# A residual stream in blocks of 512 tokens, four first input transfers, and keys and values by column halves

**Profiler page.** How to read it: one execution, slowest core, us unless ns; L and a number is a source line. 1 busy time by engine, 2 the same in 40 slices (tenths; PEclk the granted TensorE clock), 3 DMA queues, 4 the chain that set the end, 5 groups by cost and what they waited for, 6 DMA issues and landing times.

```text
span 2586.5 us, 38407 instructions; the slowest of 8 cores (2577.8 to 2586.5 us)
## 1 busy us (share of the span) xinstructions
PE 2428.2 (94%) x14042; PEld 1183.5 (46%) x14042; DVE 1502.2 (58%) x1866; ACT 1367.8 (53%) x1975; POOL 507.2 (20%) x468
## 2 busy tenths in 40 slices
PE   1999999999999999998999999998899999999997
PEld 0444444444444444444476447643344444443443
DVE  0657575876677577755611561163887577747743
ACT  2444435553344434445799779978744355424432
POOL 1010001440144024302500130010143024203410
PEclk9999999999999999998999999999999999999999
DMA  8657454883575366535730220041343444356433
GB/s 175 143 92 149 67 98 73 124 126 113 121 116 110 115 118 115 107 113 105 93 48 2 46 34 1 2 95 21 58 74 72 153 87 75 99 139 138 74 107 132
DMA packets 72121, 241.09 MB, mean 93 GB/s; under 512 B 9088, under 2 KB 10624, under 8 KB 71424
## 3 DMA queue, kind: packets, MB, share of 16 engines
q0 software_dynamic: 43136, 147.34, 35.5%
q1 hardware_dynamic: 28800, 91.28, 11.0%
HBM read 371.24 MB, written 26.21 MB: 154 GB/s over the span
## 4 chain that ended last, share of the span: by engine, by line
PE 71%; ACT 9%; DVE 7%; issue 7%; DMA 6%; POOL 0%; SPq 0%; DVEq 0%; ACTq 0%; POOLq 0%
PE ps L769 36%; PE ps L699 22%; ACT ev L1027 7%; DVE ev L861 3%; PE ps L942 3%; DMA h<-x_in 2%; PE ps L1069 2%; PE ps L1061 2%; PE ps L594 2%; DMA wsl<-wds 1%; PE ps L972 1%; DMA ra<-modw 1%; DVE ra L660 1%; DVE h L666 1%; DMA ra<-rope 1%
## 5 line engine op out<-in xcount | busy, mean ns | idle before, releaser
L769 PE MATMUL ps<-u,wsl 128*128 128x512 bf16 x4608 | 1023.1, 380 | 28.7 <-DVE ev L861 24.6
L861 DVE SCALAR_TENSOR_TENSOR ev<-ps,par,ev 128x1023 f32<-128x1023 f32 (+1 forms) x528 | 663.7, 1278 | 208.2 <-ACT zb L855 119.3
L769 PEld LDWEIGHTS ps<-u,wsl 128*128 128x128 bf16 x4608 | 445.6, 98 | 579.7 <-issue 61.8
L699 PE MATMUL ps<-ra,wsl 128*128 128x512 bf16 x2880 | 649.5, 380 | 10.0 <-DMA wsl<-wds 9.9
L851 ACT ACTIVATE ev<-ps,par 128x1024 f32<-128x1024 f32 x264 | 293.7, 1113 | 298.2 <-PE ps L769 294.2
L699 PEld LDWEIGHTS ps<-ra,wsl 128*128 128x128 bf16 x2880 | 279.7, 98 | 351.4 <-issue 23.9
L866 POOL TENSOR_TENSOR ra<-ev 128x1024 bf16<-128x1024 f32 x120 | 286.2, 2385 | 384.1 <-DVE ev L861 322.2
L1027 ACT ACTIVATE ev<-ps 128x1024 bf16<-128x1024 f32 x336 | 319.7, 1022 | 10.7 <-PE ps L1061 4.8
L864 ACT ACTIVATE ev<-ev 128x1024 f32<-128x1024 f32 x132 | 139.2, 1056 | 186.7 <-DVE ev L861 186.2
L1069 PEld LDWEIGHTS ps<-ra,ev 128*128 128x128 bf16 x2560 | 168.4, 98 | 67.6 <-issue 2.1
L1069 PE MATMUL ps<-ra,ev 128*128 128x129 bf16 x2560 | 195.5, 220 | 0.9 <-ACT ev L1027 0.7
(11 more groups left out here) (114 smaller groups left out, 1808.8 us busy)
## 6 DMA issues: line engine op xcount, KB each, us to landing
wsl<-wup POOLq DMA_DIRECT2D x132, 512.0 KB, 5.9
wsl<-wds SPq DMA_DIRECT2D x84, 704.0 KB, 4.5
wsl<-win POOLq DMA_DIRECT2D x24, 768.0 KB, 9.0
wsl<-modw POOLq DMA_DIRECT2D x29, 512.0 KB, 6.5
h<-x_in SPq DMA_DIRECT2D x48, 256.0 KB, 10.2
h_out<-h SPq DMA_DIRECT2D x48, 256.0 KB, 5.5
wds<-wdn POOLq DMA_DIRECT2D x16, 704.0 KB, 13.0
ra<-modw POOLq DMA_DIRECT2D x19, 512.0 KB, 13.0
```

What stands on the lines that cost most here:

```text
L699: ins = e.matmul(psv(b), w3[:, k, :], rhs_fn(k, ct), start=(k == 0), stop=(k == nk - 1))
L769: ins = e.matmul(psv(T, ct * 512, 512), w3[:, kc, lo:lo + 128], ud[:, kc, ct * 512:(ct + 1) * 512], start=(kc == 0), stop=(kc == KC - 1))
L861: return e.scalar_tensor_tensor(out=dst, in0=src, scalar=fck(j, s, c), in1=dst, op0=ALU.mult, op1=ALU.add)
```

**Starting point.**

| what | value |
|---|---|
| time, median of 3 runs | 2587.76 us (2587.6 to 2588.33) |
| profiled execution, time | 2587.52 us |
| profiled execution, span of the slowest core | 2586.5 us |
| TensorE matmul busy | 2428.2 us, 94% |
| VectorE busy | 1502.2 us, 58% |
| ScalarE busy | 1367.8 us, 53% |
| TensorE on the chain that ended last | 71% |
| DMA on that chain | 6% |

**Computes.**

```python
u = rms_norm(h, g) * (1.0 + scale) + shift     # scale, shift, gate: silu(c) @ mod_w[i] + mod_b[i]
h = h + gate * rms_norm(f(u), g2)
# attention: qkv = u @ w_qkv; q, k = rms_norm(q), rms_norm(k), rotary on sample tokens
# sample queries see 512 cached keys and all 2048 sample keys, prompt queries their own 256 keys
```

**Modification.** h, x_in and h_out become six blocks of 512 tokens, each with its 8 feature chunks side by side, in SBUF and in HBM. S0's part of x_in comes in four transfers of four chunks (XP = 4) where it came in sixteen of one; the other units still load chunk by chunk. Keys and values are computed half by half: for each column half four value tiles, then both key heads, with the three weight tiles loaded ahead (KVCT). Two new functions, norm_stats and norm_apply, are not called (ST1 = False).

```diff
-    x_in = din("x_in", [128, KC, TT])
+    x_in = din("x_in", [128, 6, KC, 512])
...
-        h = h_t[:].rearrange("p (k t) -> p k t", k=KC)
+        h = h_t[:].rearrange("p (b k t) -> p b k t", b=6, k=KC)
...
         def load_x(ui, after=(), cts=(0, 1), q="sp"):
             for ct in cts:
-                for kc in range(KC):
-                    c0 = ui * 1024 + ct * 512
-                    P.dma(q, h[:, kc, c0:c0 + 512], x_in[:, kc, c0:c0 + 512], 262144,
-                          reads=list(after), writes=[("h", kc, 2 * ui + ct)])
+                hb = 2 * ui + ct
+                for kc in range(0, KC, XP):
+                    P.dma(q, h[:, hb, kc:kc + XP, :], x_in[:, hb, kc:kc + XP, :], 262144 * XP,
+                          reads=list(after), writes=[("h", k, hb) for k in range(kc, kc + XP)])
...
-        def v_gen(U):
-            wt = load_w(wv, KC * 256)
-            for tt in range(8):
+        def v_gen(U, half=None, wt=None):
+            wt = wt or load_w(wv, KC * 256)
+            for tt in (range(8) if half is None else range(4 * half, 4 * half + 4)):
...
-            if kv:
+            if kv and KVCT:
+                wt = load_w(wv, KC * 256)
+                wk = [load_w(wqk[hd], KC * 128) for hd in (8, 9)]
+                for ct in range(2):
+                    yield from v_gen(U, ct, wt)
+                    for x in range(2):
+                        qk_gen(U, wk[x], 8 + x, ct)
+                        yield
+            elif kv:
                 yield from v_gen(U)
-            for hd in ([8, 9] if kv else []) + (list(range(8)) if q else []):
+            for hd in ([8, 9] if kv and not KVCT else []) + (list(range(8)) if q else []):
```

More of the change, by code:

```diff
@@ L45 @@
 XD = ()
+XP = 4
+KVCT = True
+ST1 = False
 XL = 5
-PVG = ((0,1,2,3,4,5),(6,7))
+PVG = ((0, 1, 2, 3, 4, 5), (6, 7))
 SBY = "pe"
@@ L397, in build_program @@
     wds = nc.dram_tensor("wds", [2, 8, 128, NCF * 128], BF16, kind="Internal").ap() if SCR else None
-    h_out = dout("h_out", [128, KC, TT])
+    h_out = dout("h_out", [128, 6, KC, 512])
     k_out = dout("k_out", [128, 2, TP])
@@ L616, in norm_gen @@
                     if sq == "act":
-                        P.op("act", lambda e, s=s, kc=kc, hc=hc: e.activation(out=sqv(s), in_=h[:, kc, hc:hc + 512], func=AF.Square),
+                        P.op("act", lambda e, s=s, kc=kc, hc=hc: e.activation(out=sqv(s), in_=h[:, hc // 512, kc, :], func=AF.Square),
                              reads=[("h", kc, ht)], writes=[s], cost=c_act(512))
                     else:
-                        P.op(sq, lambda e, s=s, kc=kc, hc=hc: e.tensor_tensor(out=sqv(s), in0=h[:, kc, hc:hc + 512], in1=h[:, kc, hc:hc + 512], op=ALU.mult),
+                        P.op(sq, lambda e, s=s, kc=kc, hc=hc: e.tensor_tensor(out=sqv(s), in0=h[:, hc // 512, kc, :], in1=h[:, hc // 512, kc, :], op=ALU.mult),
                              reads=[("h", kc, ht)], writes=[s], cost=c_dve(512) if sq == "dve" else c_pool(512))
@@ L632, in norm_gen @@
                     P.op("dve", lambda e, kc=kc, t=t, hc=hc, rs=rs, tv=tv: e.tensor_tensor(
-                        out=tv(t), in0=h[:, kc, hc:hc + 512], in1=fbv(rs), op=ALU.mult),
+                        out=tv(t), in0=h[:, hc // 512, kc, :], in1=fbv(rs), op=ALU.mult),
                         reads=[("h", kc, ht), rs], writes=[t], cost=c_dve(512))
@@ L644, in norm_gen, with norm_stats, norm_apply @@
                             reads=rk, writes=[UK(ct, alt)[kc]], cost=c_dve2(512))
+                    if kc % 2:
+                        yield
+        def norm_stats(U, out):
+            for ct in range(2):
+                ht = 2 * U.ui + ct
+                ss = Tile(PB, 1)
+                rs = Tile(EV, 1)
+                for kc in range(KC):
+                    s = Tile(SQ, 1)
+                    P.op("act", lambda e, s=s, kc=kc, ht=ht: e.activation(out=sqv(s), in_=h[:, ht, kc, :], func=AF.Square),
+                         reads=[("h", kc, ht)], writes=[s], cost=c_act(512))
+                    ones_sum(s, kc, ss, None, "pe")
+                    if kc % 2:
+                        yield
+                rstd(ss, rs, evv, 512, D)
+                out.append(rs)
+                yield
+        def norm_apply(U, l, ai, bpart, rss, split=False):
+            mv, cf = mvs[l], cfs[l]
+            for ct in range(2):
+                ht = 2 * U.ui + ct
+                rs = rss[ct]
+                for kc in range(KC):
+                    t = Tile(TM, 1)
+                    P.op("dve", lambda e, kc=kc, t=t, ht=ht, rs=rs: e.tensor_tensor(out=fbv(t), in0=h[:, ht, kc, :], in1=evv(rs), op=ALU.mult),
+                         reads=[("h", kc, ht), rs], writes=[t], cost=c_dve(512))
+                    A, B = cf[:, ai, kc, U.v:U.v + 1], mv[:, bpart * 8 + kc, U.v:U.v + 1]
+                    dst = u[:, kc, ct * 512:(ct + 1) * 512]
+                    rk = [t, ("coef", l, ai, U.v)] + modk(l, bpart, U.v)
+                    if split and kc % 2:
+                        P.op("act", lambda e, t=t, A=A, B=B, dst=dst: e.activation(out=dst, in_=fbv(t), func=AF.Identity, scale=A, bias=B),
+                             reads=rk, writes=[UK(ct)[kc]], cost=c_act(512, 1))
+                    else:
+                        P.op("dve", lambda e, t=t, A=A, B=B, dst=dst: e.tensor_scalar(
+                            out=dst, in0=fbv(t), scalar1=A, scalar2=B, op0=ALU.mult, op1=ALU.add),
+                            reads=rk, writes=[UK(ct)[kc]], cost=c_dve2(512))
                     if kc % 2:
@@ L663, in rstd_and_add @@
                     o.prio += LATE
-                    hv = h[:, m, hc0:hc0 + 512]
+                    hv = h[:, hc0 // 512, m, :]
                     if n == 512:
@@ L675, in rstd_and_add @@
                     if last and n == 512:
-                        P.dma("sp", h_out[:, m, hc0:hc0 + 512], hv, 262144, reads=[hk], is_output=True)
+                        P.dma("sp", h_out[:, hc0 // 512, m, :], hv, 262144, reads=[hk], is_output=True)
             for ci, ct in enumerate(U.cts):
@@ L756, in fix_column @@
             hk = [("h", m, 1) for m in range(KC)]
-            P.op("dve", lambda e: e.scalar_tensor_tensor(out=h[:, :, 1023], in0=hx_t[:, 0:8], scalar=hx_t[:, 8:9], in1=h[:, :, 1023],
+            P.op("dve", lambda e: e.scalar_tensor_tensor(out=h[:, 1, :, 511], in0=hx_t[:, 0:8], scalar=hx_t[:, 8:9], in1=h[:, 1, :, 511],
                                                          op0=ALU.mult, op1=ALU.add), reads=["hx", "hr"] + hk, writes=hk, cost=0.17)
@@ L760, in fix_column @@
                 for m in range(KC):
-                    P.dma("sp", h_out[:, m, 512:1024], h[:, m, 512:1024], 262144, reads=[hk[m]], is_output=True)
+                    P.dma("sp", h_out[:, 1, m, :], h[:, 1, m, :], 262144, reads=[hk[m]], is_output=True)
         def mm_pair(T, wt, inner, lo, alt=False):
@@ L1157, in loading @@
                     ct, kc = n // 8, n % 8
-                    c0 = ui * 1024 + ct * 512
-                    P.dma("sp", h[:, kc, c0:c0 + 512], x_in[:, kc, c0:c0 + 512], 262144,
+                    P.dma("sp", h[:, 2 * ui + ct, kc, :], x_in[:, 2 * ui + ct, kc, :], 262144,
                           reads=[("ra", 2 * i)], writes=[("h", kc, 2 * ui + ct)])
@@ L1182, in build_program @@
         make_identity()
+        rss = []
+        if ST1:
+            run(norm_stats(S1, rss))
         run(attn_in_gen(S0, True, False))
         attn_setup()
-        run(norm_gen(S1, 1, 0, 0, split=True))
+        run(norm_apply(S1, 1, 0, 0, rss, split=True) if ST1 else norm_gen(S1, 1, 0, 0, split=True))
         run(attn_in_gen(S1, True, True))
@@ L1284, in _host_layout @@
         xa = np.concatenate([xs, xp], axis=0)
-        m["x_in"] = f(xa.reshape(TT, KC, 128).transpose(2, 1, 0))
+        m["x_in"] = f(xa.reshape(6, 512, KC, 128).transpose(3, 0, 2, 1))
         m["ckT"] = f(inp["cache_k"][b, 0].transpose(2, 1, 0))
@@ L1305 @@
         r = res.results[b]
-        ho = np.asarray(r["h_out"]).transpose(2, 1, 0).reshape(TT, D)
+        ho = np.asarray(r["h_out"]).transpose(1, 3, 2, 0).reshape(TT, D)
         y_sample[b] = ho[:TS]
```

**Predicted.** The kernel was taken as bound by TensorE, busy 94% of the span, its start by transfers. 2587.8 - 20.8 (start) + 3 (less lead) - 2 (attention) gave about 2568 us, 8 in 10 between 2557 and 2579.

**After the run.** The kernel now needs 0.78% less time.

The changed kernel took 2568.74 us (median) against 2587.96 us: ratio 0.9922, 95% interval 0.9905 to 0.994. The profiled execution's slowest core had a span of 2565.9 us; TensorE's busy time hardly moved (2428.6 us, now 95% of the span).

The account below looks back on a forecast made before the run.

Parts of the forecast that it names:

- the rival, that fewer transfers save issuing time: Four 1 MB x_in transfers, 2 KB rows: first conv matmul near 50 us, 2567 to 2571 us; no chance given.
- The queues of x_in and of the weights take turns by packet, so larger packets give x_in a larger share.: Start: with 8 KB packets, all of x_in takes 32 turns of 0.80 us, 26 us, instead of 62 us.
- The start then ends with the modulation weights and the first weight tile, both in by about 44 us.: End of the start: 64 x 0.377 + 128 x 0.106 + 4.5 us, with 2 us to begin, about 44 us.
- Some 4 us of normalisation from there to the first matmul.: End of the start: some 4 us of normalisation behind the weights put the first matmul near 48 us.
- the term of 20.8 us: Start: first matmul near 48 us instead of 68.77 us, 20.8 us earlier.
- 3 us lost again because the next unit's data come with less lead.: After the start: weights and x_in of the next unit arrive with less lead, costing 3 us.
- The column halves bring 2 us at the first attention stage.: Start of attention: next normalisation writes its first half of u sooner; 2 us, as TensorE also waits for rope tables.
- the main term: Start: larger x_in packets bring the first matmul 20.8 us earlier, near 48 us.
- the sum of 2568 us: Whole kernel: 2587.8 - 20.8 + 3 - 2, about 2568 us.

**Why the prediction was right.**

The main cause of the gain (2587.96 to 2568.74 us) is the packet size of the first loads of x_in; the profile counts one packet for each row, a contiguous run, of a transfer. With rows of 8 KB the first conv matmul comes at 50.1 us instead of 68.1 us (means of eight cores), 18.0 us earlier. When only the row length in HBM was put back to 2 KB, with the same four transfers of 1 MB, the matmul was at 68.3 us and the kernel took 2583.6 us; when only the number of transfers was put back to sixteen, with rows of 8 KB, it was at 50.2 us and the kernel took 2570.6 us. So the rival, that fewer transfers save issuing time, falls.

Point by point (S0 and S1 are the two sample units of 1024 tokens; the halves are keys and values computed by column halves):

- *The queues of x_in and of the weights take turns by packet, so larger packets give x_in a larger share.* Held. From 10 to 20 us the two moved 345 and 345 packets in the kernel before, 228 and 224 in the changed one. A turn was priced at 0.80 us: from 22 to 24 us, 40 rows of x_in took 419 ns each and 39 of the weights 381 ns (share of 16 engines' time, divided by packets), 0.80 us together. All of x_in was priced at 26 us; its last transfer landed 25.1 us after its issue. The weights pay for it: the first four products with modulation weights started 3.7 us apart on average in the kernel before (12.45 to 23.57 us) and 5.4 us apart in the changed one (15.39 to 31.56 us). The transfer engines were already full in both; only the order in which the bytes came in changed. What gained was that the transfers of x_in no longer held up normalisation while weights not yet needed passed them.
- *The start then ends with the modulation weights and the first weight tile, both in by about 44 us.* The right transfers, priced too low. The last of the eight modulation blocks landed at 44.2 us and the first conv weight tile at 49.5 us, where the sum had both in.
- *Some 4 us of normalisation from there to the first matmul.* Not in that place. Normalisation ran beside the tile's transfer and ended level with it (49.4 and 49.5 us on the slowest core), and the matmul came 0.35 us after the tile's landing on every core. So 48 us was near 49.89 us because a step that does not follow made up for transfers priced some 5.5 us too short. And the kernel before began at 68.1 us on average, not at the 68.77 us of its slowest core: the term of 20.8 us measured 18.0 us.
- *3 us lost again because the next unit's data come with less lead.* Not shown. S0's conv products did take 2.2 us longer on average; TensorE stood idle 2.0 us in them where it was 0.3 us, and S1's x_in stands on the chain of waits there (15.18 us from 73.44 us). But two kernels whose start was as late as before disagree: with sixteen transfers of 2 KB rows the products took 93.3 us, 3.0 us more than before, and with four transfers of 2 KB rows 90.8 us. The cause stays open. The time came back by the end of S0's output projection (1.5 us) and after it (1.7 us).
- *The column halves bring 2 us at the first attention stage.* The size was near, the place was wrong. From S0's values to the end of S1's output projection the stage took 296.1 us before and 296.8 us after: nothing gained, and the tables for the rotary stand on the chain of waits there in both. The halves paid in the prompt unit, which has no such tables and where no idle TensorE was looked for: 77.0 us before, 73.3 us after, and 77.2 us when the halves alone were undone.

So the mechanism of the main term held, but that the sum of 2568 us came within 1 us of 2568.74 us is in part luck: the start brought 2.8 us less than priced, and a stage that had no term brought 3.7 us.

What changed in the prompt unit is seen while its values, keys and queries are computed, first in the kernel before (1717.5 to 1768 us), then in the changed one (1702 to 1747 us); the columns are stretch, its us, then busy us and instructions of TensorE, weight loads, VectorE, ScalarE, GpSimd, the granted clock, DMA share and GB/s:

```profile
1717.50:1768.00 50.50, 46.92 (x245) 23.12 (x243) 27.86 (x45) 37.43 (x74) 6.34 (x12) 1.00 0.62 122
```

```profile
1702.00:1747.00 45.00, 45.00 (x242) 23.35 (x240) 28.36 (x45) 36.61 (x73) 6.34 (x12) 1.00 0.70 132
```

TensorE had 3.6 us of gaps there and has none now, for nearly the same instructions at the same granted clock (1.00). TensorE's waits name these gaps; first the kernel before, then the kernel with the halves alone undone (waiter, releaser, us in total, times, longest):

```profile
PE ps L942 <- DVE ra L952: 3.4, 5, 1.0
```

```profile
PE ps L983 <- DVE ra L993: 3.5, 5, 1.0
```

A query product waited for VectorE to finish an earlier query, five times in each. In the changed kernel this wait is not among TensorE's waits of the stage. TensorE's other waits come behind the query products, in the attention itself, and hardly changed (7.2 and 7.1 us). Why the scheduler's other order avoids it was not tested.

**What to carry to other kernels.**

When two queues share the transfer engines, look at the packet sizes on both sides before the bytes: here the queue with small packets got a small share, whatever its number of transfers. Lay out what is needed first so that one row of a transfer is long; rows that are short in HBM alone lost the gain (first conv matmul at 68.3 us), and short rows in SBUF alone were not tried. Before pricing a larger share, find what becomes last instead; here it was the first conv weight tile, behind eight modulation blocks in its queue; with x_in landing 8.6 us later (sixteen transfers of long rows, 36.7 us) the first matmul stayed at 50.2 us. And where the chain of waits names one releaser, look for another that ended within 0.1 us of it: comparing the eight cores told the two apart.

**What the runs showed of the hardware.**

Two queues that both had work took turns row by row. From 10 to 20 us GpSimd's queue, which brings the weights (mostly rows of 4 KB as written), and SyncE's queue, which brings x_in, moved 345 and 345 packets with 2 KB rows of x_in, 224 and 228 with 8 KB rows, 350 and 355 with four transfers of 2 KB rows, and 257 and 255 with sixteen transfers of 8 KB rows. Equal numbers would also fit equal longer turns. But packet by packet (changed kernel, 5 to 25 us, 401 packets of the weights) 446 starts on SyncE's queue fall into one interval of 10 ns at the ends of the weights' packets, where the intervals around hold about 90; no interval of starts on the same queue holds over 160.

x_in had landed by 60.4 to 61.3 us with 2 KB rows (eight cores of the kernel before) and by 28.1 to 31.6 us with 8 KB rows (the changed one), at nearly equal engine time of SyncE's queue in all (27.8% and 25.6% of the first 60 us).

The Trainium skill, "DMA: Bandwidth & Descriptors", section "Queues, rings and completion order", says that each engine goes round the queues packet by packet and that a packet typically holds about 9 to 17 descriptors. The traces agree on the turns; a turn of so many rows was not seen, since here queues changed after one. The same page of the Trainium skill, section "Rules for kernel authors", advises transfers of at least 1 MiB for the highest bandwidth; here 1 MB transfers with short rows took 2583.6 us and 256 KB transfers with long rows 2570.6 us, so beside a second busy queue the row decided.
